# Later load of the output weights, and the first four projection blocks begun ahead of the stage's end, in a two-layer hybrid diffusion backbone on 8 cores

### Which function is being tuned?

```python
def trunk_layer(x, ...):                       # two layers, D = 1024
    h = rms_norm(x, norm1_g) * (1.0 + scale1) + shift1
    u_pool, u_hy, u_q, u_k, u_v = split(h @ w_in)
    y_pool = pool_mixer(u_pool, ...)           # 256 channels
    y_hy = hyena_mixer(u_hy, ...)              # 256 channels
    y_na = attend(q, k, v)                     # 512 channels
    y = jnp.concatenate([y_pool, y_hy, y_na], axis=-1) @ w_out
    x = x + gate1 * y
    h = rms_norm(x, norm2_g) * (1.0 + scale2) + shift2
    x = x + gate2 * (jnp.square(jax.nn.relu(h @ w_up)) @ w_down)

def hyena_mixer(u, ...):
    x1, x2, v = jnp.split(short_conv(u, conv_w, conv_b), 3, axis=-1)
    z = v
    for o, gate in enumerate((x1, x2)):        # two long convolutions, by transforms
        conv = two_sided_fft_conv(z, k[:, 0, o], k[:, 1, o])
        z = gate * (conv + hy_bias[o] * z)
    return z
```

### Which lines change?

The load of `wo6` is issued by GpSimd after it has combined frequency tile j = 5 of the first convolution (o = 0), and no longer before the first one. TensorE, ahead of its drain at the end of the hyena stage, multiplies the chunks kc 0, 1, 4, 5 of the first four projection blocks (16 matmuls), each block after VectorE has read its bank, waits for `wo2`, and adds the chunks 6 and 7 (8 matmuls). In the tail these four blocks add the chunks 2 and 3 only (8 matmuls).

```diff
--- before.py
+++ after.py
@@ -1581,6 +1581,8 @@
             for o in range(2):
                 for j in range(8):
                     combine(o, j)
+                    if (o, j) == (0, 5):
+                        pool_wout()
                 gate, dst, d0 = (x1T, vT, 0) if o == 0 else (x2T, yhT, 2)
                 for par in range(2):
                     for n in (0, 2):
@@ -1633,7 +1635,6 @@
         pe_short()
         act_short()
         dve_short()
-        pool_wout()
         pe_conv()
         act_conv()
         dve_conv()
@@ -1642,6 +1643,22 @@
         wo2 = A.at("wo2", [128, 2, D], BF16, TOP)
         pool.wait_ge(*at("ie", l, 1, 7, 1))
         pool.dma_start(out=wo2[:, :, :], in_=rows(w_out[l], 768, 1024, 0, D)).then_inc(*dsig("wo2", l))
+
+        def pe_wout_begin():
+
+            pe.wait_ge(*at("wo6", l))
+            for n in range(4):
+                pe.wait_ge(*at("gst", l, 1, 0, n))
+                for kc in (0, 1, 4, 5):
+                    pe.matmul(BANK[n], lhsT=wo6[:, kc, n * 128:(n + 1) * 128], rhs=yT[:, kc, blk(0)], start=(kc == 0),
+                              stop=False)
+            pe.wait_ge(*at("wo2", l))
+            for n in range(4):
+                for kc in (6, 7):
+                    pe.matmul(BANK[n], lhsT=wo2[:, kc - 6, n * 128:(n + 1) * 128], rhs=yT[:, kc, blk(0)], start=False,
+                              stop=False)
+
+        pe_wout_begin()
         end_stage()
         return wo2
 
@@ -1682,16 +1699,14 @@
                 eng.wait_ge(*at("rl" if pg % 2 == 0 else "mres", l, pg // 2, pn))
 
         def pe_tail():
-            pe.wait_ge(*at("wo6", l))
             for n in range(32):
                 b, dc = divmod(n, 8)
                 if n >= 4:
                     pe.wait_ge(*at("res", l, n - 4))
-                for kc in range(8):
-                    if n == 0 and kc == 6:
-                        pe.wait_ge(*at("wo2", l))
+                for kc in range(8) if n >= 4 else (2, 3):
                     w = wo6[:, kc, dc * 128:(dc + 1) * 128] if kc < 6 else wo2[:, kc - 6, dc * 128:(dc + 1) * 128]
-                    m = pe.matmul(BANK[n % 4], lhsT=w, rhs=yT[:, kc, blk(b)], start=(kc == 0), stop=(kc == 7))
+                    m = pe.matmul(BANK[n % 4], lhsT=w, rhs=yT[:, kc, blk(b)], start=(kc == 0),
+                                  stop=(kc == (7 if n >= 4 else 3)))
                 m.then_inc(*sig("womm", l, n))
                 if dc == 3 and b >= 1:
                     N2.pe_sum(b - 1, by)
```

### What did one profiled run look like?

How to read it: one execution, slowest core, us unless ns; L and a number is a source line. 1 busy time by engine, 2 the same in 40 slices (tenths; PEclk the granted TensorE clock), 3 DMA queues, 4 the chain that set the end, 5 groups by cost and what they waited for, 6 DMA issues and landing times.

```text
span 2465.0 us, 37979 instructions; the slowest of 8 cores (2433.2 to 2465.0 us)
## 1 busy us (share of the span) xinstructions
PE 2078.1 (84%) x12464; PEld 1041.6 (42%) x12464; DVE 1041.0 (42%) x1670; ACT 938.2 (38%) x1528; POOL 773.0 (31%) x762
## 2 busy tenths in 40 slices
PE   4588878687858788899999969788677789999999
PEld 1132354454434433344444445444345334444444
DVE  4534653344557943112130443545587451221303
ACT  3244357567621026222212457777401162112020
POOL 1023437151025613333424016150055304233250
PEclk8588989798979999999999979999889999999999
DMA  9668344927165560867671035141374602222213
GB/s 195 144 201 268 118 119 120 142 73 134 27 164 156 167 94 10 131 110 139 108 145 18 1 64 119 52 119 45 90 227 147 102 1 35 35 42 40 40 18 137
DMA packets 207891, 252.39 MB, mean 102 GB/s; under 512 B 11158, under 2 KB 160951, under 8 KB 206263
## 3 DMA queue, kind: packets, MB, share of 16 engines
q0 software_dynamic: 105056, 75.32, 22.8%
q1 hardware_dynamic: 98040, 143.20, 18.9%
q10 hardware_dynamic: 4608, 31.46, 3.8%
HBM read 267.58 MB, written 57.67 MB: 132 GB/s over the span
## 4 chain that ended last, share of the span: by engine, by line
PE 64%; DMA 9%; ACT 8%; DVE 8%; issue 7%; POOL 2%; SPq 1%; POOLq 1%; ACTq 0%; DVEq 0%
PE ps L1707 17%; PE ps L1722 16%; PE ps L927 4%; PE ps L480 4%; PE ps L1694 4%; PE ps L1331 4%; DMA slab<-w_mod 3%; PE ps L942 2%; PE ps L1448 2%; DMA oddt<-oddt 1%; ACT hT L350 1%; PE ps L1086 1%; DMA sl<-w_mod 1%; PE ps L805 1%; PE ps L1071 1%
## 5 line engine op out<-in xcount | busy, mean ns | idle before, releaser
L1782 DVE SCALAR_TENSOR_TENSOR xT<-ps,modv,xT 128x512 f32<-128x512 f32 x256 | 192.1, 751 | 680.0 <-PE ps L1722 680.0
L1707 PE MATMUL ps<-hT,wr 128*128 128x512 bf16 x2048 | 449.5, 381 | 17.5 <-ACT rl L1750 17.5
L1722 PE MATMUL ps<-yT,wr 128*128 128x512 bf16 x2048 | 447.5, 380 | 0.0
L1821 POOL TENSOR_TENSOR yT<-rl 128x512 bf16<-128x512 bf16 x256 | 265.1, 1038 | 316.2 <-ACT rl L1750 315.9
L1750 ACT ACTIVATE rl<-ps 128x512 bf16<-128x512 f32 x256 | 152.3, 597 | 495.3 <-PE ps L1707 484.4
L1707 PEld LDWEIGHTS ps<-hT,wr 128*128 128x128 bf16 x2048 | 200.3, 98 | 260.3 <-issue 24.7
L1722 PEld LDWEIGHTS ps<-yT,wr 128*128 128x128 bf16 x2048 | 199.9, 98 | 240.7 <-issue 3.0
L1167 ACT ACTIVATE PT<-ps 128x576 bf16<-128x576 f32 (+7 forms) x256 | 156.3, 638 | 28.3 <-PE ps L1086 25.7
L1187 DVE TENSOR_TENSOR PT<-PT,ebt 128x576 bf16<-128x576 bf16 (+7 forms) x256 | 112.5, 448 | 116.6 <-ACT PT L1167 114.0
L927 PE MATMUL ps<-hT,wnext 128*128 128x512 bf16 x512 | 125.2, 389 | 6.7 <-ACTq L225 4.6
L1694 PE MATMUL ps<-yT,wo 128*128 128x512 bf16 x512 | 116.1, 389 | 15.8 <-POOLq L225 15.8
(11 more groups left out here) (181 smaller groups left out, 2959.4 us busy)
## 6 DMA issues: line engine op xcount, KB each, us to landing
fr<-fwdE SPq DMA_DIRECT2D x64, 256.0 KB, 4.7
kb<-khat SPq DMA_DIRECT2D x64, 256.0 KB, 4.1
fr<-invE SPq DMA_DIRECT2D x64, 256.0 KB, 4.3
wr<-w_up POOLq DMA_DIRECT2D x16, 1024.0 KB, 11.7
wr<-w_down POOLq DMA_DIRECT2D x16, 1024.0 KB, 11.8
ebx<-biasbank ACTq DMA_DIRECT2D x16, 960.0 KB, 10.0
etab<-ebx ACTq DMA_DIRECT2D x16, 960.0 KB, 8.3
ebt<-etab SPq DMA_DIRECT2D x16, 960.0 KB, 5.3
```

The costliest lines, as they stand in the source:

```text
L1707: m = pe.matmul(BANK[n % 4], lhsT=ring[r % 4][:, k, (fc % 4) * 128:(fc % 4 + 1) * 128], rhs=hT[:, k, blk(b)], start=(k == 0), stop=(k == 7))
L1722: m = pe.matmul(BANK[n % 4], lhsT=ring[r % 4][:, fc, (dc % 4) * 128:(dc % 4 + 1) * 128], rhs=actT[:, fc, blk(b)], start=(fc == 0), stop=(f ...
L1782: dve.scalar_tensor_tensor(out=xT[:, dc, blk(b)], in0=BANK[n % 4], scalar=modv[:, l, 40 + dc:41 + dc], in1=xT[:, dc, blk(b)], op0=ALU.mult ...
L1821: pool.tensor_tensor(out=actT[:, fc, blk(b)], in0=rl[n % 2][:, :], in1=rl[n % 2][:, :], op=ALU.mult).then_inc(*sig("sqr", l, fg, n))
```

### How fast was the old version?

| | |
|---|---|
| time, median of 3 runs (lowest, highest) | 2467.44 us (2463.78, 2469.41) |
| profiled execution: its own time, and its span on the slowest core (core 3) | 2466.6 us, 2465.0 us |
| mean granted TensorE clock of the 8 cores | 0.918 to 0.926 |
| busy, share of the span: PE, DVE, ACT, POOL | 84%, 42%, 38%, 31% |
| projection matmuls (L1694), 128x512 | 512, 116.1 us busy |
| DMA share 700-705, 705-710 us, layer 0 (1760-1765, 1765-1770 us, layer 1) | 1.03, 1.04 (1.06, 1.07) |
| granted clock in the same stretches | 0.50 in all but the third, 0.60 there |
| last input projection matmul (L1331) of layer 0; first matmul on `oddt` | starts 689.74 us; 709.45 us, after 15.56 us idle |
| landing of an `oddt` load, 685-800 us: shortest, median, longest | 6.4, 9.0, 18.5 us |
| landing of `wo2`: shortest and longest | 5.3, 7.8 us |
| DMA share 750-760, 760-770, 770-780, 780-790, 790-800 us | 0.74, 0.63, 0.53, 0.24, 0.10 |
| DVE busy 750-770 us | 20.0 of 20 us |
| TensorE idle before the first projection matmul, layer 0 and layer 1 | 6.7, 9.1 us |
| the two rounds of o = 0 and o = 1 in layer 0 end with gating at about | 790 and 872 us |

### Did it help?

New time over old: 0.9881, so faster.

The changed kernel takes 2438.14 us (median of four, lowest 2436.13) against 2468.43 us (median of four, lowest 2463.78): the ratio is 0.9881, 95% interval 0.9858 to 0.9903, that is 24 to 35 us less.

The account below looks back on a forecast made before the run. TensorE was taken to bound each layer's end but to stand idle at both places changed. The terms sum to 2 x (10 - 5 + 3) = 16 us gained: 2451, rounded to 2450 us, range 2433 to 2464.

Parts of the forecast that it names:

- Taking the load away lets the first table load land in about 8 us, 10 us gained per layer.: Convolution start: without `wo6` beside it, the first `oddt` load lands in about 8 us, not 18.5; 10 us gained per layer.
- Behind tile 5 the load makes the streamed tiles late, 5 us lost per layer.: First convolution behind j = 5, DMA share 0.63 to 0.74: `fr` and `kb` tiles arrive late; 5 us lost per layer.
- At the meeting `wo2` keeps part of the gap, 3 us gained per layer.: At the meeting: 16 matmuls run at once, eight after `wo2` lands, eight behind it; 3 us gained per layer.
- The MLP behind is a TensorE chain that keeps it.: MLP behind the projection: a TensorE chain that keeps the summed 16 us gain, giving 2451 us, rounded to 2450.
- The way to the other side: `oddt` stays slow, giving back 3 us; moved load starves loop 9 us per layer; meeting gives nothing: 2479 us; slower 0.06.

### Why the forecast had the direction and too little of the gain

The forecast was 2450 us, in a range of 2433 to 2464; measured were 2438.1, so the range held, but the gain was forecast at 17 us and is 29 (ratio 0.9881). The main cause of the gain is that the 1.5 MB load of the output weights no longer travels beside the first load of the odd transform table (`oddt`), on which the convolution waits: from the first transform to the first matmul on that table it was 17.9 and 16.8 us in the two layers and is 6.3 and 6.4 (medians of the 8 cores, as all stage times below).

- **"Taking the load away lets the first table load land in about 8 us, 10 us gained per layer."** Right, and nearly in size: the awaited load, the second of the first pair, landed in 7.3 us on the slowest core, and the stage lost 11.6 and 10.4 us. With only the load moved the same stage fell by 11.5 and 9.5 us; with half of the load put back it came to 11.3 us, near midway. The landings took 5.3 to 7.7, 9.7 to 14.9 and 13.9 to 19.1 us with none, half and all of the load beside them (all cores, both layers). The trace of the kernel before shows how the bytes delay it: from 698 to 704 us the slowest core's DMA engines served 394 packets of GpSimd's load (2 KB each, median 172 ns) and 396 packets of SyncE's queue (0.5 KB, median 40 ns). The queues had nearly the same number of packets, and so the table's queue had only 0.18 of the engines' time. The page DMA: Bandwidth & Descriptors of the Trainium skill says, under "Queues, rings and completion order", that each DMA engine takes turns between its queues packet by packet; these counts agree.

- **"Behind tile 5 the load makes the streamed tiles late, 5 us lost per layer."** The mechanism was right, the size was twice too large. (Tile 5 is the sixth of the first convolution's eight frequency tiles, behind which the load is now issued.) TensorE waited for late tiles, 5.4 and 5.6 us per layer, and VectorE for late spectra, 2.4 to 4.7 us (at most 1.3 us before), but the stretch in which they fall, from the first inverse matmul on the table to the second convolution's first transposition, grew by 2.7 and 2.5 us only, from 22.8 and 22.7 us. At that very place TensorE had waited 3.7 us for GpSimd's products already; that wait is gone, so its idle time grew by about 1.8 us, and the median time at the lower granted clock (0.50) in this stretch went from 3.4 to 6.8 us. How the growth divides between the two was not tested. The term took a wait's length for its cost, without asking what already stood there. (The 7.2 us that it started from are a tile's piece of the chain; TensorE itself stood idle for 7.9 us there.) With the load issued behind the gating that ends the first convolution, where the DMA share was 0.14, all but about 0.5 us of this cost was gone and both layers together were 4.8 us shorter.

- **"At the meeting `wo2` keeps part of the gap, 3 us gained per layer."** Here `wo2` is the last quarter of the output weights. Again the right mechanism with the size too small: from the last inverse to the first MLP matmul it was 69.6 and 69.7 us and is 64.5 and 63.8, that is 5.1 and 5.9 us. With the load left at its old place and only the early blocks it was 4.3 and 3.8. The mis-sized term is the work behind the landing of `wo2`. Before, 32 matmuls followed it, the first 9 at half the clock (0.43 us each, 3.8 us in the slowest core's first layer); now 8 follow, then 0.2 to 0.4 us of meeting, for which the forecast had counted 0.5 us without a row, then 8 more. The forecast gave the first eight 2 to 3 us, as after a long gap, and of the 3 to 4 us that its own end points left (885 against 881 to 882) it counted 3. In the changed kernel 3.6 us of other matmuls fill the gap's first part. On 12 of 16 passes (8 cores, two layers) only 2.8 to 3.0 us of waiting are left; in nine of these the eight matmuls took 1.9 us, all at the full level (2.4 GHz), in three 2.5 to 2.9 us. Where the wait was 5.0 us, in layer 0 of core 3, they took 3.5 us, at the lower level (1.2 GHz), and that core had the longest stretch of all in this layer, 67.5 us. So the early blocks are work moved into the gap, and on most passes TensorE also loses less clock behind it: the time at the lower level in this stretch fell from a median of 6.8 us in both layers to 1.7 us in the first and 0 in the second.

- **"The MLP behind is a TensorE chain that keeps it."** Right: the slowest core was 29.6 us ahead at the last layer's first MLP matmul and 29.6 us ahead at the end.

- **The way to the other side** (the table slow by its own 2 MB, the loop starved for 9 us, nothing at the meeting, 2479 us) did not occur in any of its three parts.

The sum of the three terms, in medians of the cores, is 22.0 - 5.2 + 11.0 = 27.8 us in place of 20 - 10 + 6 = 16; the stretches as wholes shrank by 26.1 us. The other 3 us up to the measured time lie outside these stretches or in which core is the slowest. Core 3, the slowest in both traces, is already 3.1 us ahead where the first stretch begins, gains 23.1 us in the two stretches and 3.4 us between them. The change acts in neither of these other places, and the lead there was not traced to it: at the first stretch's start the median core is no earlier than before (685.3 us in both), so that these 3.1 us look like chance. No run was made for it.

### What carries over to other kernels?

A load that nothing waits for soon still has a price if it is issued beside one that everything waits for: look at what the DMA share is when it is issued, and at what is in flight, not at when it is needed. Price it by the wait that it adds at its new place less the wait that already stands there, and prefer a stretch where TensorE works on what is already in SBUF and the DMA share is low: the same 1.5 MB cost 11 us, 2.6 us or about 0.5 us per layer by its place alone. Work moved ahead of a meeting can be worth more than its own length if it shortens an idle gap: here 3.6 us of matmuls moved into the gap gained 5.1 and 5.9 us.

### What did the runs show of the hardware that was not expected?

- GpSimd's drain (the instruction with which it enters the meeting), behind the issue of `wo2`, ended when the load landed. The slowest core's chain in the kernel before at both meetings is below; the loads, issued at 870.76 and 1935.70, landed after 5.3 and 7.8 us, and the projections began at 876.46 and 1943.85:

```profile
869.57 1.26 POOL yT L1589
870.83 5.38 POOLq L225
...
1935.77 7.84 POOLq L225
```

  So before the change the meeting was a wait for `wo2` under another name, although the first matmul behind it does not read `wo2`. On all 8 cores and in both layers that matmul started 0.37 to 0.46 us after the landing, and so it did in the kernel with the load alone moved. No run was made with `wo2` issued elsewhere.

- The granted clock did not follow the idle time before alone. Ahead of the last inverse TensorE idles 3.76 us in the trace of before and 3.75 us in that of after; the eight matmuls behind it took 1.89 us in one and 3.57 us in the other:

```profile
858.40 1.89 PE L1431 MATMUL ps<-fr,Y 128*128 128x512 bf16 x8 [3.76 <-POOL Y L1578]
```

```profile
847.73 3.57 PE L1431 MATMUL ps<-fr,Y 128*128 128x512 bf16 x8 [3.75 <-POOL Y L1578]
```

  In the kernel before, the stretch from the second convolution's first transposition to the end of the last inverse takes 80.0 to 84.5 us from core to core, with the same instructions and at most 1.4 us of waiting for `fr`; where it took 80.0 us the granted clock was 0.50 for 3.4 us of it, where it took 84.3 us or more for 13.7 us. The page TensorE: Matmul & The Clock Gate of the Trainium skill says in Part 1 that the count of slow matmuls at a kernel's start differs from run to run of one kernel; these rows show the like between cores in mid-kernel. Differences of under 4.5 us in this stretch on one core are therefore no evidence.

- The two loads of the first `oddt` pair fared very differently. SyncE issued them at 690.20 and 690.80 us, GpSimd the `wo6` load at 690.67 us (core 3 of the kernel before; the row of SyncE holds both):

```profile
690.20 1.27 SPq L213 DMA_DIRECT2D oddt<-oddt  x2
690.67 0.82 POOL L1631 DMA_DIRECT2D wo<-w_out  x1 [60.95 <-PE ps L1331]
```

  The first landed after 7.5 us, the second after 18.5 us, just behind the `wo6` load (18.2 us). Over all cores and both layers the medians are 5.2 and 17.1 us, against 4.6 and 5.7 us in the changed kernel.

- Beside the `wo6` load the core's DMA moved only 165 and 175 GB/s from 695 to 705 us, against 298 GB/s from 710 to 715 us, behind it. The share was 0.97 to 1.03 in all three stretches: a full share says that the engines are taken, not how much they move.
